# Seven-block units in an fp32 decoder trunk: three per phase in place of two, spread apart

**Trace summary.** The page is one execution under the profiler, slowest core; times in us unless marked ns, Lnnn a source line. Parts: engine busy times, 40 slices in busy tenths (PEclk is TensorE's granted clock), DMA queues, the critical chain, the costliest instruction groups (busy, mean ns, idle before and its releaser), DMA issues.

```text
span 2100.2 us, 25376 instructions
## 1 busy us (share of the span) xinstructions
PE 2061.0 (98%) x10493; PEld 1741.3 (83%) x10493; DVE 1503.2 (72%) x1431; ACT 1116.2 (53%) x1180; POOL 79.9 (4%) x110
## 2 busy tenths in 40 slices
PE   7999999999999999999999999999999999999998
PEld 5888887888888789988888888988888888988886
DVE  6885556885976568868776885779758776557884
ACT  5454555554654465655545554446545554556453
POOL 1000000000000002210000000000000000000000
PEclk9999999999999999999999999999999999999999
DMA  5755533655456384454575655565464665523751
GB/s 204 241 200 166 175 101 100 221 195 185 165 176 203 120 262 121 122 198 163 179 242 161 220 188 164 171 200 201 164 229 130 219 228 170 164 81 100 240 201 70
DMA packets 216838, 369.54 MB, mean 176 GB/s; under 512 B 9900, under 2 KB 92164, under 8 KB 216212
## 3 DMA queue, kind: packets, MB, share of 16 engines
q1 hardware_dynamic: 216020, 363.65, 52.5%
q0 software_dynamic: 704, 4.28, 0.5%
HBM read 366.81 MB, written 1.08 MB: 175 GB/s over the span
## 4 chain that ended last, share of the span: by engine, by line
PE 87%; DVE 5%; ACT 4%; POOL 1%; issue 1%; DMA 1%; SPq 0%; POOLq 0%; DVEq 0%; ACTq 0%
PE bank L1424 59%; PE bank L1545 14%; PE bank L1430 7%; ACT w_hi L645 2%; PE bank L1577 2%; DVE w_lo L996 2%; DVE arena L1295 2%; PE bank L1717 1%; PE bank L1709 1%; PE bank L1463 1%; DMA stage<-in_ssd_w_in 1%; POOL yms L579 0%; ACT arena L893 0%; PE bank L1710 0%; PE bank L1718 0%
## 5 line engine op out<-in xcount | busy, mean ns | idle before, releaser
L996 DVE TENSOR_TENSOR w_lo<-stage,w_hi 128x2048 fp32r<-128x2048 f32 (+1 forms) x248 | 560.8, 2264 | 231.5 <-ACT w_hi L645 230.6
L645 ACT ACTIVATE w_hi<-stage 128x2048 fp32r<-128x2048 f32 (+1 forms) x248 | 468.8, 1891 | 309.5 <-PE bank L1424 204.6
L996 DVE TENSOR_TENSOR w_lo<-arena,w_hi 128x2048 fp32r<-128x2048 f32 (+1 forms) x149 | 337.7, 2267 | 146.5 <-ACT w_hi L645 146.5
L1424 PE MATMUL bank<-w_hi,xt_hi 128*128 128x512 f32 (+1 forms) x1040 | 412.4, 397 | 7.1 <-ACT par L764 4.6
L1424 PE MATMUL bank<-w_lo,xt_hi 128*128 128x512 f32 (+1 forms) x1040 | 406.8, 391 | 0.0
L645 ACT ACTIVATE w_hi<-arena 128x2048 fp32r<-128x2048 f32 (+1 forms) x149 | 282.8, 1899 | 188.7 <-PE bank L1424 132.5
L1424 PE MATMUL bank<-w_hi,xt_lo 128*128 128x512 f32 (+1 forms) x1040 | 383.1, 390 | 0.0
L1424 PE MATMUL bank<-w_hi,mt_hi 128*128 128x512 f32 x864 | 341.4, 395 | 1.3 <-DVE mt_lo L1202 1.1
L1424 PE MATMUL bank<-w_hi,mt_lo 128*128 128x512 f32 x864 | 337.3, 390 | 0.0
L1424 PE MATMUL bank<-w_lo,mt_hi 128*128 128x512 f32 x864 | 336.8, 390 | 0.0
L1424 PEld LDWEIGHTS bank<-w_hi,xt_hi 128*128 128x128 f32 x1040 | 198.0, 190 | 50.8 <-issue 10.5
(11 more groups left out here) (191 smaller groups left out, 2345.9 us busy)
## 6 DMA issues: line engine op xcount, KB each, us to landing
stage<-in_ffn_w_gu SPq DMA_DIRECT2D x97, 1024.0 KB, 5.2
arena<-in_ffn_w_gu SPq DMA_DIRECT2D x63, 1024.0 KB, 5.2
stage<-in_ffn_w_down SPq DMA_DIRECT2D x92, 512.0 KB, 4.3
arena<-in_ffn_w_down SPq DMA_DIRECT2D x84, 512.0 KB, 4.3
stage<-in_ffn_w_gu SPq DMA_DIRECT2D x24, 512.0 KB, 4.7
arena<-in_sb_w_qkv SPq DMA_DIRECT2D x16, 512.0 KB, 4.2
stage<-in_sb_w_qkv SPq DMA_DIRECT2D x16, 512.0 KB, 4.4
stage<-in_ssd_w_in SPq DMA_DIRECT2D x8, 1024.0 KB, 5.1
```

The source lines that it names most:

```text
L645: act.activation(w_hi[q][:, 0:c], stage[s][:, 0:c], ACT.Copy).then_inc(hi_done, 1)
L996: dve.tensor_tensor(w_lo[q][:, 0:c], stage[s][:, 0:c], w_hi[q][:, 0:c].bitcast(F32), ALU.subtract).then_inc(lo_done, 1)
L1424: mm = pe.matmul(out_, x_[a], w[b], start=start and (a, b) == (0, 0), stop=stop and (a, b) == (1, 0))
```

**Starting point.**

- measured, median of 3: 2105.67 us (2099.37 to 2107.24)
- profiled execution, its own time: 2101.92 us
- its span: 2100.2 us
- TensorE busy: 2061.0 us (98%)
- VectorE busy: 1503.2 us (72%)
- ScalarE busy: 1116.2 us (53%)
- chain that ended last: PE 87%, DVE 5%, ACT 4%
- DMA, mean: 176 GB/s

**Task.**

```python
D_MODEL, SEQ, DEPTH, D_FF = 1024, 256, 4, 2816
def rmsnorm(x, g):
    y = x * lax.rsqrt(jnp.mean(x * x, axis=-1, keepdims=True) + RMS_EPS)
    return y * g
def swiglu(x, w_gu, w_down):
    gate, up = jnp.split(x @ w_gu, 2, axis=-1)
    return (jax.nn.silu(gate) * up) @ w_down
for i in range(DEPTH):
    x = x + 0.5 * swiglu(rmsnorm(x, ffn1_norm[i]), ffn1_w_gu[i], ffn1_w_down[i])
    h = rmsnorm(x, mix_norm[i])
    ...
    x = x + m
    x = x + 0.5 * swiglu(rmsnorm(x, ffn2_norm[i]), ffn2_w_gu[i], ffn2_w_down[i])
return rmsnorm(x, final_norm)
```

**Change tried.** The units are P S H S P S in place of P S P S P H, so three are of the seven-block kind. `DOWNS` says how many waiting down blocks each unit takes in; with it the order of a phase is G0 G1 U0 U1 | B11 A1 B22 D0 D1 A3 B21 A2 A4 | H0 H1 D0 | B11 A1 B22 D1 D0 A3 B21 A2 A4 | G0 G1 D0 U0 U1 D1 | B11 A1 B22 D0 A3 B21 A2 A4 | D1 D0 D1. The weight sums are now additions (with signs turned in the sums of activations and of parts), all still on VectorE, since `BY_DMA` is 0. The transposes of the last unit's hidden values stand within the down block after A4. The copy of the mixers' vectors in the first phase stands ahead of the block's split on ScalarE. There are six slots for blocks, and two activation areas share one place.

```diff
--- before.py
+++ after.py
@@ -44,11 +44,12 @@
 
 BLOCK = 2048
 SPLIT_SLOTS = 3
-STAGE_SLOTS = 5
+STAGE_SLOTS = 6
 SSD_STAGE_SLOTS = 3
 
 
-UNITS = "PSPSPH"
+UNITS = "PSHSPS"
+DOWNS = (0, 2, 1, 2, 2, 1)
 
 
 def unit_col(u):
@@ -63,23 +64,33 @@
 
 def ffn_order():
 
-    order = []
+    order, turned, waiting = [], {}, []
     for u, kind in enumerate(UNITS):
-        down = [(u - 1, f"D{j}") for j in range(down_parts(u - 1))] if u else []
+        own = {"P": ("G0", "G1", "U0", "U1"), "H": ("H0", "H1"),
+               "S": ("B11", "A1", "B22", "A3", "B21", "A2", "A4")}[kind]
+        own = [(u, name) for name in own]
+        lead, head = {"P": (1, 2), "H": (1, 2), "S": (2, 3)}[kind]
+        if u:
+            waiting += [(u - 1, f"D{j}") for j in range(down_parts(u - 1))]
+        now, waiting = waiting[:DOWNS[u]], waiting[DOWNS[u]:]
+        order += own[:lead]
+        if u:
+            turned[u - 1] = len(order) - 1
+        order += own[lead:head]
         if kind == "P":
-            order += [(u, "G0"), (u, "G1")] + down[:1] + [(u, "U0"), (u, "U1")] + down[1:]
-        elif kind == "H":
-            order += [(u, "H0"), (u, "H1")] + down
+            order += now[:1] + own[2:] + now[1:]
         else:
-            order += [(u, "B11"), (u, "T1"), (u, "B22")] + down + [(u, "T3"), (u, "B21"), (u, "T2"), (u, "T4")]
-    return order + [(len(UNITS) - 1, f"D{j}") for j in range(down_parts(len(UNITS) - 1))]
-
-
+            order += now + own[head:]
+    turned[u] = len(order) - 1
+    return order + waiting + [(u, f"D{j}") for j in range(down_parts(u))], turned
+
+
+FFN_ORDER, TURNED_AFTER = ffn_order()
 N_UNITS, N_SUMS = len(UNITS), UNITS.count("S")
-FFN_ORDER = ffn_order()
-HOME = {"T1": "B11", "T2": "B11", "T3": "B12", "T4": "B21"}
-LAST_USE = {"B11": "T2", "B12": "T3", "B22": "B21", "B21": "T4"}
-SUM_STEP = {"T1": 1, "T3": 2, "T2": 3, "T4": 4}
+HOME = {"A1": "B11", "A2": "B11", "A3": "B12", "A4": "B21"}
+LAST_USE = {"B11": "A2", "B12": "A3", "B22": "B21", "B21": "A4"}
+BY_DMA = 0
+SUM_STEP = {"A1": 1, "A3": 2, "A2": 3, "A4": 4}
 FILLERS = (((0,), (1,)), ((), (2,)), ((), (3,)), ((), (4,)))
 LAST_FILLERS = ((5,), (6,), (7,))
 
@@ -231,8 +242,10 @@
                 slot_of[n], loaded[n] = place(p, i, None, dmas_of(p, i))
                 continue
             u, name = FFN_ORDER[i]
-            if name == "T1":
+            if name == "B11":
+                slot_of[n], loaded[n] = home[p, u, name] = place(p, i, name, 1)
                 home[p, u, "B12"] = place(p, i, "B12", 1)
+                continue
             if name in HOME:
                 slot_of[n], loaded[n] = home[p, u, HOME[name]]
             else:
@@ -300,8 +313,7 @@
         xg = area(QUARTERS * 512, True).rearrange("p (i c) -> p i c", i=QUARTERS)
         xn = area(HALVES * D).rearrange("p (h c) -> p h c", h=HALVES)
         squares = area(QUARTERS * 512).rearrange("p (i c) -> p i c", i=QUARTERS)
-        sg = area(2 * 512).rearrange("p (h c) -> p h c", h=2)
-        hid = area(2 * 512).rearrange("p (h c) -> p h c", h=2)
+        sg, hid = squares[:, 0:2, :], squares[:, 2:4, :]
         p1 = area(512)
         p5 = area(512)
         p57 = area(512)
@@ -440,7 +454,7 @@
 
         def hidden_at(u):
 
-            return 4 if u == N_UNITS - 1 else 0
+            return 4 * (u % 2)
 
         def sum_pair(i):
 
@@ -636,8 +650,13 @@
                 s, q, c = slot_of[n], n % SPLIT_SLOTS, block_columns(n)
                 p = max(r for r in range(n_phases) if base[r] <= n)
                 u, name = FFN_ORDER[n - base[p]] if PHASES[p][0] == "ffn" else (0, None)
-                if name in HOME:
-                    act.wait_ge(w_summed, 4 * sums_before(nth("ffn", p), u) + SUM_STEP[name])
+                sums = sums_before(nth("ffn", p), u)
+                if name in SUM_STEP:
+                    act.wait_ge(w_summed, len(SUM_STEP) * sums + SUM_STEP[name])
+                elif name == "A2":
+                    act.wait_ge(a2_in, 16 * (sums + 1))
+                elif name == "A3":
+                    act.wait_ge(a3_in, 16 * (sums + 1))
                 else:
                     act.wait_ge(stage_in[s], loaded[n])
                 if n >= SPLIT_SLOTS:
@@ -729,41 +748,40 @@
 
                 def released(u, name, i):
 
-                    if name in ("G0", "H0") and u >= 1:
-                        hidden_hi(u - 1)
-                    elif name == "G1":
+                    if name == "G1":
                         silu(u, i, 512, lambda h: bank[4 + h][:, :])
                     elif name == "H1":
                         silu(u, i, 256, lambda h: bank[4 + h][:, 0:256])
                     elif name == "B11":
                         part(p1, bank[4], i)
-                    elif name == "T1":
+                    elif name == "A1":
                         part(p5, bank[5], i)
-                        hidden_hi(u - 1)
-                    elif name == "T2":
+                    elif name == "A2":
                         part(p16, bank[4], i)
-                    elif name == "D0" and u == N_UNITS - 2:
-                        hidden_hi(u + 1)
+                    for v in range(N_UNITS):
+                        if TURNED_AFTER[v] == i and (v, name) != (u, "A4"):
+                            hidden_hi(v)
 
                 def released_by_sums(u, name):
 
                     if name == "B21":
                         silu_summed(u, 0)
-                    elif name == "T4":
+                    elif name == "A4":
                         silu_summed(u, 1)
+                        if u == N_UNITS - 1:
+                            hidden_hi(u)
 
                 for i in range(len(FFN_ORDER)):
+                    if i == 2 and p == 0:
+                        act.wait_ge(par_ps, 2)
+                        act.activation(par[:, N_NORM:], tb[0][:, 0:N_TAP + N_REST], ACT.Copy).then_inc(par_sb, 1)
                     if i >= 1:
                         released(*FFN_ORDER[i - 1], i - 1)
                     split(b0 + i + 2)
                     if i >= 1:
                         released_by_sums(*FFN_ORDER[i - 1])
-                    if i == 2:
-                        if p == 0:
-                            act.wait_ge(par_ps, 2)
-                            act.activation(par[:, N_NORM:], tb[0][:, 0:N_TAP + N_REST], ACT.Copy).then_inc(par_sb, 1)
-                        if N_SUMS:
-                            x_sums_hi()
+                    if i == 2 and N_SUMS:
+                        x_sums_hi()
 
             def attention(p):
                 a = nth("attention", p)
@@ -1084,9 +1102,9 @@
                     dve.wait_ge(part_summed, 5 * sums_before(f, u) + 4)
                     dve.tensor_tensor(hid[:, h, :], hid[:, h, :], sg[:, h, :], ALU.mult).then_inc(gated, 1)
 
-                def part_sum(u, to, a, b, copies):
+                def part_sum(u, to, a, b, copies, op):
                     dve.wait_ge(part_copied, 3 * sums_before(f, u) + copies)
-                    dve.tensor_tensor(to, a, b, ALU.add).then_inc(part_summed, 1)
+                    dve.tensor_tensor(to, a, b, op).then_inc(part_summed, 1)
 
                 def hidden_lo(u):
                     for b in range(down_parts(u)):
@@ -1098,23 +1116,28 @@
                 def weight_sum(u, name):
 
                     w = lambda b: stage[home[p, u, b][0]][:, :]
-                    if name == "T1":
+                    done = len(SUM_STEP) * sums_before(f, u)
+                    if name == "A1":
                         dve.wait_ge(stage_in[home[p, u, "B12"][0]], home[p, u, "B12"][1])
                         to, a, b = w("B11"), w("B12"), w("B11")
-                    elif name == "T3":
+                    elif name == "A3":
+                        dve.wait_ge(stage_in[home[p, u, "B22"][0]], home[p, u, "B22"][1])
                         to, a, b = w("B12"), w("B22"), w("B12")
-                    elif name == "T2":
+                    elif name == "A2":
                         to, a, b = w("B11"), w("B22"), w("B11")
                     else:
-                        dve.wait_ge(w_summed, 4 * sums_before(f, u) + SUM_STEP["T2"])
+                        if BY_DMA:
+                            dve.wait_ge(a2_in, 16 * (sums_before(f, u) + 1))
+                        else:
+                            dve.wait_ge(w_summed, done + SUM_STEP["A2"])
                         to, a, b = w("B21"), w("B21"), w("B11")
-                    dve.tensor_tensor(to, a, b, ALU.subtract).then_inc(w_summed, 1)
+                    dve.tensor_tensor(to, a, b, ALU.add).then_inc(w_summed, 1)
 
                 def x_sums():
-                    for i, (a, b, op) in enumerate(((xg[:, 1, :], xg[:, 3, :], ALU.add),
+                    for i, (a, b, op) in enumerate(((xg[:, 1, :], xg[:, 3, :], ALU.subtract),
                                                     (x_sum[:, 0, :], xg[:, 0, :], ALU.subtract),
```

(59 more changed lines are left out.)

**Outcome.** The edit cost 2.2% of the run time.

The changed kernel takes 2149.57 us (median of 4; 2143.50 to 2155.31) against 2103.01 us before: a ratio of 1.0218, 95% interval 1.0199 to 1.0237, so 2.2% slower.

A forecast was written before the change was run, and what follows sets the result against it. VectorE was taken to hold up TensorE in each phase's third seven-block unit. The terms -21.8 - 4 + 8 x 6.7 gave +27.8 us, 2133 us, lowered to 2131 as waits may overlap; range 2112 to 2144.

The forecast's parts named there:

- The main cause: Third seven-block unit of each ffn phase: VectorE, already full, delays the last transposes to +34.8 against +28.1, 8 x 6.7 us.
- One VectorE wait inside that chain: Third seven-block unit, after the A3 sum: VectorE waits 1.9 us for ScalarE's high part, moving +31.4 to +33.3.
- The removed work: Eight ffn phases: one more seven-block unit each, 12 products fewer at 0.227 us, 2.72 us a phase, 21.8 us in all.
- every matmul was priced at the full clock: TensorE's products counted at 0.227 us each and other transposes in the third unit at 0.87 us, without a clock term.
- the first two seven-block units: New order of each ffn phase: both keep two down blocks inside (10.9 us of TensorE work) and should run as now.
- The one-off gain: Earlier copy of the vectors: removes most of the 4.6 us that TensorE waits for it once, say 4 us.

**Why the prediction was right in direction and too small.**

The forecast was 2131 us with a range of 2112 to 2144; 2149.57 us were measured, above the range. It said slower, for the right main reason, but its sum had 28 us of slowdown where 46.6 came.

**The main cause, and it held.** In the third seven-block unit of each ffn phase VectorE cannot keep up, because only one down block of TensorE work stands inside the unit. The prediction put the last transposes of hidden values at 34.8 us after the unit's first product block (B11), with 28.1 for TensorE without waits. The trace after has 35.1, so 7.0 us lost a phase against 6.7 forecast. Experiments bear it out. With the same work but two down blocks inside that unit the kernel took 2103.48 us, 46 us less. With that unit's last three weight sums cut to 16 columns it took 2100.82 us, 49 us less. Of each some 10 us are likely the clock's (see below).

**One VectorE wait inside that chain, held.** The prediction said that 1.9 us pass in which VectorE waits for ScalarE's high part of A3, right after the A3 sum. The trace shows 1.98. With the A2 sum moved into that gap, where VectorE was idle, the last transposes came 2.08 us earlier a phase, and the kernel took 2127.19 us.

**The removed work, held.** Twelve matmuls at 0.227 us are 2.72 us a phase. A phase grew by some 6.5 us, and that is what the terms give: 7.0 lost in the unit, 1.9 by the clock and 0.3 behind the 256-column unit (both follow), less 2.7.

**The step that failed: every matmul was priced at the full clock.** The wait before the last transposes is 2.46 us of idle TensorE, and in the 5 us after it the granted clock is 0.66 on average, part of them at 1.2 in place of 2.4 GHz. Those transposes take 1.64 us where 0.87 stood before, and the 48 matmuls after them 12.00 us where 10.93 stood: 1.8 to 1.9 us a phase that the sum did not have, some 15 us over eight. With 11 unused matmuls in that wait the two fall to 1.05 and 10.93 us, the granted clock stays at 1.00, and the kernel took 2139.26 us, 10.3 less, though it ran more matmuls. That is inside the forecast range. The profiled execution is the slowest of four, and the clock differs among them: 2155.31 us at a mean clock of 0.988, 2152.84 at 0.989, 2146.29 at 0.992, 2143.50 at 0.994. By the run with the wait filled, the median holds some 10 us of this cost, and the slowest execution some 15. The profile before had such a price in it: behind a wait of 4.64 us, early in the first phase, the granted clock was 0.50 over 5 us, and 48 matmuls took 13.89 us where 10.88 is usual. The Trainium skill, in "TensorE: Matmul & The Clock Gate", section "What's actually happening", says that the throttled state is the default one and that activity releases it; the trace agrees, as the clock came back while TensorE worked.

**Two smaller terms were missing.** The prediction said that the first two seven-block units would run as before. The second now stands behind the unit of 256 columns. Its four transposes (0.44 us) are shorter than a part copy on ScalarE that its B22 product needs (0.61 us, done 0.77 us after A1's product), which costs 0.3 us a phase. And the stretch of the third ffn phase with the SSD phase grew by 13.4 us, from 425.88 to 439.32, so 7 us more than an ffn phase alone. There, on the chain, 84 matmuls take 21.52 us in place of 18.41, and 48 take 12.73 in place of 11.16, at a lower granted clock (0.75 against 0.85 over comparable 23 us); the rest is a transfer of SSD weights, 15.91 us on the chain against 13.54. With two down blocks in the third unit, and with its sums cut, the 84 and 48 matmuls were as slow (21.5 to 21.6 and 12.75), with the A2 sum moved only the 48 were (12.64), and with the 11 unused matmuls neither (18.45 and 11.16). Why it differs between those kernels stays open.

**The one-off gain was undersized.** Some 4 us were forecast from copying the vectors earlier. TensorE's wait there fell from 4.64 to 0.52 us, and as the granted clock no longer dropped behind it (1.00 in place of 0.50 over the next 5 us), the next 48 matmuls took 11.13 us in place of 13.89. In the chain, before and after:

```profile
30.74 13.89 PE bank L1424 x48
```

```profile
27.30 11.13 PE bank L1445 x48
```

The forecast had the wait, and not the clock behind it: the same step failed, the other way. The first phase ran 189.13 us in place of 189.50 in spite of the 6.5 us that it lost at its end: 6.9 us gained.

The sum from the two traces: -21.8 (work) + 8 x 7.0 (third unit) + 8 x 1.9 (clock behind it) + 8 x 0.3 + 7 (SSD stretch) - 6.9 (start) + 0.7 (the first phase's entry comes later) = +52.6 us, against 53.4 between the two spans.

**Where the saved 21.8 us went once the main cause is undone.** With two down blocks in the unit the kernel only equals the one before (0.9998). From the unit's last product to the last transposes 4.8 us pass in its trace, nearly all with work in a row: on VectorE the low part of the unit's first down block (2.2 us) and one part sum, silu on ScalarE, and the gate product on VectorE. TensorE has 2.7 us of other work there, and so the last transposes still come 2.1 us late in each phase. Before, the last unit's transposes lay behind a down block, and the chain shows no wait there. That, 8 x 2.1 = 17 us, takes most of the 21.8; it was the same 2.1 us with the sums cut. The stretch with the SSD phase takes more, 432.2 us in that kernel against 425.9 before. By these lengths (an estimate) the 2.1 us would go if the last part sum stood ahead of the low part, which is 2.2 us long; no kernel was run with that order, or with the row taken away in another manner.

**What to carry to other kernels.**

Count the helper engine's work per unit, not per kernel: VectorE was busy 76% overall, and still TensorE had to wait for it in each stretch where its 24 us of work met less TensorE work than before. A change that moves work off the bottleneck engine should keep filler work for that engine inside the stretch where the helper is full. It is likely better, too, to leave the last dependent chain of a phase behind a whole block, as the kernel before did; that alone was not tried. Price a new wait of TensorE with what it does to the clock behind it: here 2.46 us of idle time cost 1.9 us more where the lower clock followed.

**What the runs showed of the hardware.**

An idle stretch of 2.46 us before the transposes, with waits of 0.55, 1.39 and 1.38 us ahead of it, was followed by the lower clock in all eight phases of the changed kernel's trace. With two down blocks in the unit, or with its sums cut to 16 columns, only one wait is left, of 1.88 us (2.1 in one phase of each): the lower clock followed in one phase of eight and in none. With the A2 sum moved, the same 2.46 us stand behind waits of 0.68 and 0.83 us, and it followed in four of eight. So the length of the last wait alone does not decide it; what else does, these runs do not tell.

VectorE's instructions overlap a little: a 128x2048 fp32 sum is 2.28 us long, but the next instruction starts 2.20 us after its start. The trace agrees in the length with the Trainium skill, which in "VectorE: DVE Perf Modes", section "The TRN2 errata — SBUF-src ops pay a fixed extra latency per instruction", gives 2291 ns for an fp32 `tensor_tensor` over 2048 columns. A count by the 2.20 us came within 0.3 us of the measured chain.
